# Regrouping the next input tile ahead of the gelu in the state-space part of a decoder step

## The edit

ScalarE's call of `regroup` for the next tile, in every second half turn, stands ahead of the gelu of this half turn and of the issue of the spreading copies; before, it stood at the end of the half turn, behind both. Nothing else is changed.

```diff
                     act.wait_ge(xx_done, ahead + 1)
                     act.copy(into[:, groups(ahead)], XX).then_inc(xx_out, 1)
+                if n >= 0 and n % 2 == 0 and n // 2 + 1 < KT:
+                    regroup(n // 2 + 1)
                 if 1 <= n <= HALVES:
                     i, s = divmod(n - 1, 2)
                     act.wait_ge(y_done, n)
...
                     spread_kernel(ahead)
                 if ahead == HALFWAY:
                     keep_columns(0)
-                if n >= 0 and n % 2 == 0 and n // 2 + 1 < KT:
-                    regroup(n // 2 + 1)
             keep_columns(1)
```

## The computation

```python
h = x * (1.0 + scale_m) + shift_m
uf = h.reshape(nb, t, SSM_GROUPS, SSM_GROUP)              # 64 groups of 16 channels
bu_r = jnp.einsum('btgh,gph->btgp', uf, bbr)              # and bu_i; 64 complex states a group
_, _, sr, si = lax.associative_scan(_ssm_combine, (a_r, a_i, xr, xi))
y = (jnp.einsum('btgp,ghp->btgh', sr, c_re) - jnp.einsum('btgp,ghp->btgh', si, c_im)
     + d_skip.reshape(SSM_GROUPS, SSM_GROUP) * uf)
g = jax.nn.gelu(y.reshape(nb, t, D_MODEL))
out = (g @ w_glu_a) * jax.nn.sigmoid(g @ w_glu_b)
```

## Where the time went without the edit

| | |
|---|---|
| median of 3 runs | 1813.73 us (1808.77 to 1850.65) |
| profiled execution, its time | 1810.56 us |
| its span, slowest core (core 6) | 1808.8 us |
| spans of all cores | 1795.8 to 1808.8 us |
| TensorE matmul busy | 1616.0 us (89%) |
| TensorE weight load busy | 1495.1 us (83%) |
| VectorE busy | 724.1 us (40%) |
| ScalarE busy | 421.9 us (23%) |
| GpSimd busy | 501.9 us (28%) |

### One profiled run, no edit

How to read it: one execution, slowest core, us unless ns; L and a number is a source line. 1 busy time by engine, 2 the same in 40 slices (tenths; PEclk the granted TensorE clock), 3 DMA queues, 4 the chain that set the end, 5 groups by cost and what they waited for, 6 DMA issues and landing times. The chain is left out here.

```text
span 1808.8 us, 26237 instructions; the slowest of 8 cores (1795.8 to 1808.8 us)
## 1 busy us (share of the span) xinstructions
PE 1616.0 (89%) x11282; PEld 1495.1 (83%) x11282; DVE 724.1 (40%) x1231; ACT 421.9 (23%) x648; POOL 501.9 (28%) x336
## 2 busy tenths in 40 slices
PE   3458788789998899999999999999989999777997
PEld 2235555579997799999999999999979999466997
DVE  6578999512116351413131313131473111463102
ACT  2213333231116513131313131313242000241100
POOL 3724131013333424242424242424432121410000
PEclk9669898899998999999999999999999999788998
DMA  8378999451111021111111111111011111428980
GB/s 218 108 206 266 278 281 272 120 164 47 47 47 47 1 70 48 47 47 47 47 47 47 47 47 48 47 47 59 24 47 47 62 48 59 131 83 223 301 291 13
DMA packets 139749, 186.65 MB, mean 103 GB/s; under 512 B 6129, under 2 KB 96593, under 8 KB 139636
## 3 DMA queue, kind: packets, MB, share of 16 engines
q1 hardware_dynamic: 121108, 170.98, 30.7%
q10 hardware_dynamic: 16496, 7.87, 1.9%
q0 software_dynamic: 2032, 6.13, 1.1%
HBM read 170.64 MB, written 1.72 MB: 95 GB/s over the span
## 5 line engine op out<-in xcount | busy, mean ns | idle before, releaser
L1097 PE MATMUL ps<-hhi,first_whi 128*128 128x344 f32 x1344 | 436.2, 325 | 12.2 <-DVE first_wlo L1082 8.3
L1098 PE MATMUL ps<-hhi,first_wlo 128*128 128x344 f32 x1344 | 431.6, 321 | 0.0
L1099 PE MATMUL ps<-hlo,first_whi 128*128 128x344 f32 x1344 | 431.5, 321 | 0.0
L1097 PEld LDWEIGHTS ps<-hhi,first_whi 128*128 128x128 f32 x1344 | 255.1, 190 | 14.8 <-DVE first_wlo L1082 8.6
L1098 PEld LDWEIGHTS ps<-hhi,first_wlo 128*128 128x128 f32 x1344 | 254.7, 190 | 1.2 <-issue 0.7
L1099 PEld LDWEIGHTS ps<-hlo,first_whi 128*128 128x128 f32 x1344 | 254.8, 190 | 0.0
L1097 PE MATMUL ps<-kk,first_whi 128*128 128x344 f32 x768 | 247.1, 322 | 1.7 <-POOL first_wlo L1082 1.1
L1099 PE MATMUL ps<-kk,first_whi 128*128 128x344 f32 x768 | 245.5, 320 | 0.0
L1098 PE MATMUL ps<-kk,first_wlo 128*128 128x344 f32 x768 | 244.4, 318 | 0.0
L1082 POOL TENSOR_TENSOR first_wlo<-first_wraw,first_whi 128x2048 fp32r<-128x2048 f32 x26 | 120.2, 4622 | 253.9 <-ACT first_whi L1076 253.9
L1560 DVE SCALAR_TENSOR_TENSOR pair<-ps,pair 128x344 f32<-128x344 f32 x96 | 49.6, 517 | 292.3 <-ACT pair L1467 290.9
(11 more groups left out here) (437 smaller groups left out, 2269.7 us busy)
## 6 DMA issues: line engine op xcount, KB each, us to landing
ring<-w_ada_in SPq DMA_DIRECT2D x43, 1024.0 KB, 10.1
e_raw<-mlp_w_in SPq DMA_DIRECT2D x32, 1024.0 KB, 18.5
wraw<-mlp_w_in SPq DMA_DIRECT2D x16, 1024.0 KB, 5.3
first_wraw<-mlp_w_in SPq DMA_DIRECT2D x16, 1024.0 KB
r_rot<-both SPq DMA_DIRECT2D x32, 256.0 KB, 6.1
ring<-w_ada_kv_in SPq DMA_DIRECT2D x8, 1024.0 KB, 8.1
first_wraw<-w_kv_in SPq DMA_DIRECT2D x6, 1024.0 KB
wada<-w_ada_in SPq DMA_DIRECT2D x5, 1024.0 KB, 15.0
```

Of the source, the lines that this page charges most:

```text
L1097: pe.matmul(out, lhs[0], rhs[0], start=first, stop=False)
L1098: pe.matmul(out, lhs[1], rhs[0], start=False, stop=False)
L1099: return pe.matmul(out, lhs[0], rhs[1], start=False, stop=last)
```

## Forecast, written ahead of the run

The prediction took VectorE, nearly full, as the bound, with the DMA engines as full. It took 0.8 us a pair for six pairs, 5 us, off 1813.7 and forecast 1808 us, 80% between 1798 and 1816.

## On the chip

The kernel now needs 0.91% more time.

| | before | after |
|---|---|---|
| median of 8 runs each | 1812.87 us | 1829.58 us |
| ratio to before | | 1.0091, 95% interval 1.0077 to 1.0105 |
| profiled execution: its time, span of the slowest core | 1810.56, 1808.8 us (core 6) | 1828.6, 1826.8 us (core 7) |
| stage, median of the cores, longest | 267.3, 271.3 us | 273.9, 286.5 us |
| rest of the program, from the end of the stage | 1450.7 to 1459.0 us | 1453.4 to 1465.4 us |

The kernel became slower by 0.9%.

What follows compares the result with a forecast made beforehand.

Steps and rivals of the forecast that it cites:

- The wait to be removed: State-space part: TensorE waits for ScalarE's regroup of the next input tile, seven waits, 25.4 us; removing 2.9 us each promised 20 us.
- the fit ahead of the gelu: ScalarE, long half turn: regroup (1.96 us) and load issue (0.59 us) just fit the idle 2.71 us; the gelu keeps its time.
- VectorE as the ceiling: State-space part: VectorE nearly full, 29.4 of 31.2 us per pair of half turns, so only 5 us of 20 gained.
- TensorE's waits for the modulation weights: State-space part: TensorE, coming earlier, would wait instead for modulation weights and VectorE's scan and generated weights; no separate size given.
- The rival that came true: ScalarE's DMA queue: input load ahead of kernel-row copies, 1.5 us later in seven half turns, about 1824 us; no separate chance.

## Afterwards

### Why the prediction was wrong

**The main cause.** By moving the regroup, the change also moved the 512 KB load of the next input tile, which ScalarE issues right behind it, from behind the four spreading copies of the kernel rows to 0.7 us ahead of them, in the same DMA queue. The copies then landed in 10.9 us in the mean instead of 6.8, and up to 18.8. ScalarE must see them land before it refills the kernel buffer, and waited 67.5 to 96.5 us per core instead of 28.3 to 37.2; TensorE in turn waited 4.0 to 18.4 us per core for ScalarE's copy behind that one (`cb`), a wait that the kernel before doesn't have. With only the issue of this load put back behind the copies, and the regroup left early, the kernel took 1808.59 us (ratio 0.9989 to before) against 1829.58 (1.0091).

**The wait to be removed, and the fit ahead of the gelu: right.** The prediction said that 1.96 us of regroup and 0.59 us of issue fit into 2.71 us of idle time. They did: ScalarE still waited 0.77 us for the outputs, and the gelu kept its place 2.87 us after the copy. TensorE's wait for the regroup fell from 25.4 to 2.1 us.

**VectorE as the ceiling: half right, and too low.** The prediction put the removed wait at 20 us (2.9 us in seven half turns) and counted on only 5 of them, because VectorE was 94% busy in the half turns read. With the early regroup and the load behind the copies, the stage (from a core's first regroup to its last gelu) shrank by 5.5 us in the median of the cores, near the 5 counted on, and the ratio of the times, 0.9989, is not told from 1 by its interval. TensorE's waits for the modulation weights grew from 8.2 to 20.0 us in the mean of the cores, as the prediction had it. But with the load placed in the short half turn the stage was 11.2 us shorter (on another chip), and with the loads left out 10.8, the time then by 0.65%. VectorE was still 96% busy in the former (144.24 of 150 us on one core, 141.78 before), but did 189 operations in these 150 us instead of 176. A full engine had been read as fixed work, but its operations are not of fixed length: the same one of the scan (L1018) took 1.45 us at 204.12 us of the trace before, with GpSimd busy beside it, and 0.69 us at 221.00, with GpSimd idle; that GpSimd is the reason was not tested. So some 11 us of the stage were to be had, not 5.

**The rival that came true, at the wrong size: this step failed.** The prediction named it: the input load ahead of the copies in ScalarE's DMA queue. But it priced it at 1.5 us in seven half turns, which gives 1824 us, took that size from no row of a trace, and left it outside the range of 1798 to 1816; it forecast a gain of 0.3%, and the kernel lost 0.9%. Measured, the copies landed 4.1 us later in the mean (10.9 against 6.8), over the five half turns of a core that have a gelu, an early regroup and a load (the first pair has no gelu yet, the last tile no load). In the worst 12 of 40 half turns they landed after 12 us or more, and these took 23.9 us instead of 16.7. The row for it was in the trace: the load landed 10.3 us (median) after its issue, up to 15.8, and the copies 6.3. Estimated from these, a copy issued 0.7 us behind such a load in the same queue lands after 9.6 us, and after some 15 behind the longest; and ScalarE's wait for the copies was already there in 9 half turns, 30.3 us in all, so ScalarE had no slack there to take it.

The Trainium skill bears on this. Its page "DMA: Bandwidth & Descriptors", section "Queues, rings and completion order", says that ScalarE's queue is one row with a ring on each of the 16 DMA engines, and that each engine takes the descriptors of a ring in order. The trace agrees in part: behind loads of 16.5 and 8.8 us the copies, issued 0.75 us later, landed after 15.7 and 8.0 us, together with them, but in 23 of the 40 half turns the median of the four copies landed 0.5 to 5.3 us before the load. What holds throughout is that a slow load goes with slow copies (6.1 to 7.9 us behind loads of under 8 us, 11.9 to 18.8 behind loads of over 15). That alone could also be DMA engines that are busy for both; with the load in another queue at nearly the same moment, and slow there too (13.0 us on the slowest core), the copies landed in 6.8 us, which speaks against it.

**The mean hid the slowest core.** The time of the kernel is that of its slowest core. In the mean of the cores the stage grew by 7.8 us (267.1 to 274.9), in the longest by 15.2. The same load landed after anything from 4.6 to 20.3 us, for reasons that were not found, so the late landings also widened the spread: stages of 262.9 to 271.3 us before, 265.5 to 286.5 after.

### What to carry to other kernels

A moved instruction takes along what is issued right behind it: list the DMA issues inside the moved part, and for each queue write down the order before and after. Price a small transfer that comes to stand behind a large one by the large one's landing in this stage, its longest as well as its median, less the head start, and look whether anyone already waits for the small one, and who waits for that engine in turn. Here the way to have the early regroup without the harm was to split the helper: compute ahead of the gelu, the load behind the copies or a half turn later. Both shortened the stage; neither made the kernel faster than before by more than its interval (ratios 0.9989 and 0.9968).

### What the runs showed of the hardware

- What stands ahead in the same queue holds a small transfer up, the same load in another queue did not: with the 512 KB load 0.7 us ahead in the same queue the 64 KB copies landed in 10.9 us in the mean; with the load at nearly the same moment in the sync engine's queue they landed in 6.8. The load took about as long in both (medians of 8.9 to 14.7 and of 10.5 to 13.0 us on the cores). The Trainium skill says in the section "Queues, rings and completion order" of "DMA: Bandwidth & Descriptors" that a DMA engine goes round between the queues that have work; these two landings agree with that. It also says, in "Issuing engines are not separate DMA queues", that spreading issues over engines saves only issue time; here it saved some 4 us of landing for the small copies, and took it from the modulation loads (TensorE's waits for them 12.5 to 28.5 us with the load behind the copies in ScalarE's queue, 31.9 to 46.4 then). For the landing of a small transfer the measurement decides.
- The same 512 KB load took 7.4 us with a late regroup and its issue in the short half turn, 12.0 with an early regroup and the same place of issue (medians of the slowest cores), and 4.6 to 20.3 us issued ahead of the gelu of the long half turn. What set this was not tried.
- Issuing is not of fixed cost: three spreading copies took ScalarE 1.9 to 2.1 us to issue in most half turns, at most 3.42 before the change, and 5.14 us behind the load in the half turn shown.
